# Computing the second part's S5 gate products in its state-space stage, with a third of the row steps of the gate stage placed later

## The diff under test

The second part's 16 S5 gate products move from the gate stage into the 16 units of its state-space stage, behind the product that is there. Their sigmoids (256 columns each) are kept in SBUF for four of them (room of the queries); ten are laid in one of two staging tiles and stored to DRAM (128 KB each) by a DMA of ScalarE's queue; the last two stay in the staging tiles. Behind the state-space stage two DMAs read the ten back into room that its constants held. The gate stage keeps the `w_proj_a` slabs; its row steps are 4 a turn instead of 6, so 32 in place of 48, and all constants behind it are 16 smaller. Row steps within the heads or the units could be set by two new constants, which are 0.

```diff
@@ -90,6 +90,8 @@
 TAIL = H0 + 384
 REST_EX, REST_SUMS = H0 + 256, BT + 256
 HID = (HT, E)
+ZA_STAGE = MG + KD * NP[1]
+ZA_KEPT, ZA_SPILLED = 4, 10
 OWN_SUM = E + 4096
 GATE_BUFS = BB
 LATE_SUM = UA
@@ -99,7 +101,7 @@
 S5_PAIR = 8 + KD
 PAIRS_A = S5_PAIR + 2 * (CHUNKS + 1) + 3 + 4 * KD + 2
 PAIRS_WQ = (PAIRS_A, PAIRS_A + 2 * HEADS + 2 * CHUNKS + 2 + KD + 2 + 4)
-READ_IN_B, PRODUCTS_TO_OUT = 162, 322
+READ_IN_B, PRODUCTS_TO_OUT = 162 + KD, 322
 KEYS_TURN, GT2_TURNS = (7, 4), (8, 12)
 LEAD = 24
 U_END = (128, 256, 288)
@@ -176,10 +178,12 @@
     return older[-1] if older else None
 
 
-AFTER_S5 = 0
+IN_HEADS = 0
+IN_UNIT = 0
+AFTER_S5 = IN_HEADS + IN_UNIT * NB * CHUNKS
 AFTER_POOL = AFTER_S5 + 8
 AFTER_PB = AFTER_POOL + 16
-AFTER_ZA = AFTER_PB + 48
+AFTER_ZA = AFTER_PB + 32
 AFTER_OUT = AFTER_ZA + 32
 AFTER_LATE = AFTER_OUT + 40
 AFTER_HOTS = AFTER_LATE + 32
@@ -200,7 +204,7 @@
 assert FOLD_AT < FOLDED[0]
 BUFFER_OF, BUFFER_USES, BUFFER_BEFORE = [], [], []
 for _n in range(STEPS_END + LAST_STEPS):
-    _open = [0, 1, 2] + ([3, 4] if _n >= AFTER_HOTS else []) + ([5] if _n < U_END[2] else [])
+    _open = [0, 1, 2] + ([3, 4] if _n >= AFTER_HOTS else []) + ([5] if AFTER_S5 <= _n < U_END[2] else [])
     _last = {_r: max([_k for _k in range(_n) if BUFFER_OF[_k] == _r], default=None) for _r in _open}
     _r = min(_open, key=lambda r: (-1, r) if _last[r] is None else (_last[r], r))
     BUFFER_OF.append(_r)
@@ -290,6 +296,18 @@
 
         def sig(p, j):
             return V(PH + NP[p] * (2 + j), NP[p])
+
+        za_stage = [V(ZA_STAGE + TP * j, TP) for j in range(2)]
+        za_spilled = ((CT, 0, KW), (US, KW, ZA_SPILLED))
+
+        def za_gate(m):
+
+            n = m - ZA_KEPT
+            if n < 0:
+                return V(QT + TP * m, TP)
+            if n >= ZA_SPILLED:
+                return za_stage[n % 2]
+            return V(CT + TP * n, TP) if n < KW else V(US + TP * (n - KW), TP)
 
         gt2P, gt2S = V(BB, D), V(CT, D)
         xa = [V(XA + D * a, D) for a in range(3)]
@@ -396,6 +414,8 @@
                     if p == 0:
                         whole(w_ada, SH2 + m)
                     whole(w_in, 2 * KD + m)
+                    if p == 1:
+                        whole(w_in, KD + m)
                 for m in range(4):
                     half(w_glu, m)
                 if p == 1:
@@ -414,10 +434,10 @@
                         whole(w_ada, SC2 + m)
                 branch_b_done = used["product_done"].n
                 for i in range(8):
-                    whole(w_in, KD + 2 * i)
                     if p == 0:
+                        whole(w_in, KD + 2 * i)
                         whole(w_ada, SC2 + 8 + i)
-                    whole(w_in, KD + 2 * i + 1)
+                        whole(w_in, KD + 2 * i + 1)
                     half(w_pa, i)
                     if p == 1 and i == 2:
                         sp.wait_ge(s["product_done"], branch_b_done)
@@ -715,6 +735,7 @@
                         else:
                             main16(hT[p])
                             next_in(c, unit)
+                            main16(hT[p])
                         s5_out(unit, L)
                 if p == 0:
                     for unit in range(NB):
@@ -762,10 +783,10 @@
                         ada()
                 pe.wait_ge(s["ya_ready"], p + 1)
                 for m in range(8):
-                    main16(hT[p])
                     if p == 0:
+                        main16(hT[p])
                         ada()
-                    main16(hT[p])
+                        main16(hT[p])
                     main8(yaT[p])
                 pe.wait_ge(s["merged_ready"], p + 1)
                 for m in range(KD):
@@ -1042,6 +1063,25 @@
                 ada(GT1 + KW + m)
             done("ub_ready")
 
+            def za_out(m):
+
+                n = m - ZA_KEPT
+                if n >= 2:
+                    act.wait_ge(za_stored[n % 2], 16 * (n // 2))
+                read(za_stage[n % 2] if n >= 0 else za_gate(m), ACT.Sigmoid)
+                if 0 <= n < ZA_SPILLED:
+                    act.wait_ge(s["acc_free"], acc.n + 2)
+                    act.dma_start(za_rows[n], za_stage[n % 2]).then_inc(za_stored[n % 2], 16)
+
+            def za_back():
+
+                act.wait_ge(s["s5_done"], 2)
+                for j in range(2):
+                    act.wait_ge(za_stored[j], 16 * (ZA_SPILLED // 2))
+                for at, lo, hi in za_spilled:
+                    act.dma_start(V3(at, hi - lo, TP), za_rows[lo:hi].rearrange("k p n -> p k n")
+                                  ).then_inc(s["za_in"], 16)
+
             def s5(p):
 
                 for c in range(CHUNKS):
@@ -1049,6 +1089,8 @@
                         if p == 0:
                             ada(SH2 + NB * c + b)
                         read(mT[p][:, NB * c + b, :], ACT.Sigmoid)
+                        if p == 1:
+                            za_out(NB * c + b)
                         if b == 2:
                             act.wait_ge(s["pair_full"], pairs.step(2))
                             if c < CHUNKS - 1:
@@ -1065,6 +1107,8 @@
                 act.wait_ge(s["y_ready"], p + 1)
                 z = V(UA, KW * NP[p])
                 fn(z, z, ACT.Gelu).then_inc(s["z_ready"], 1)
+                if p == 1:
+                    za_back()
                 for m in range(KW):
                     read(yaT[p][:, m, :], ACT.Sigmoid, bias=bgluT[:, m:m + 1])
                 done("glu_ready")
@@ -1077,12 +1121,12 @@
                     if p == 0:
                         ada(SC2 + i)
                 for i in range(8):
-                    if i > 1:
-                        act.wait_ge(s["piece_done"], pieces.n)
-                    read(sig(p, 2 * (i % 2)), ACT.Sigmoid)
                     if p == 0:
+                        if i > 1:
+                            act.wait_ge(s["piece_done"], pieces.n)
+                        read(sig(p, 2 * (i % 2)), ACT.Sigmoid)
                         ada(SC2 + 8 + i)
-                    read(sig(p, 2 * (i % 2) + 1), ACT.Sigmoid)
+                        read(sig(p, 2 * (i % 2) + 1), ACT.Sigmoid)
                     for j in range(2):
                         piece_out(p, j)
 
@@ -1625,6 +1669,8 @@
                               lambda w: w.rearrange("p (a t) -> p a t", a=NA)[:, :, L - 1]))
                         if b == 0 and c > 0:
                             outputs(uaT[p][:, :, L * c - L:L * c], L)
+                        if p == 1:
+                            steps(IN_HEADS + IN_UNIT * (NB * c + b + 1))
 
             dve.wait_ge(s["ua_ready"], 1)
             chunks(0)
@@ -1735,12 +1781,16 @@
                     gated(m, m % 2)
                     if p == 1:
                         steps(AFTER_POOL + m + 1)
+                if p == 1:
+                    dve.wait_ge(s["za_in"], 16 * len(za_spilled))
+                    dve.wait_ge(s["acc_free"], READ_IN_B)
                 for i in range(8):
-                    acc.step(2)
+                    if p == 0:
+                        acc.step(2)
                     for j in range(2):
-                        gated(2 * i + j, j, sig(p, 2 * (i % 2) + j))
+                        gated(2 * i + j, j, sig(p, 2 * (i % 2) + j) if p == 0 else za_gate(2 * i + j))
                     if p == 1:
-                        steps(AFTER_PB + 6 * (i + 1))
+                        steps(AFTER_PB + 4 * (i + 1))
                 pieces.step(32)
                 dve.wait_ge(s["piece_done"], 2 + pieces.n)
                 signal("merged_ready")
@@ -1870,6 +1920,7 @@
 
             for hd in range(HEADS):
                 head(hd, 0)
+                steps(min(hd, IN_HEADS))
             for r in range(4):
                 p4 = slice(32 * r, 32 * r + 32)
                 did(cp(ixS[p4], ids[2][p4, 32 * r:32 * r + 32]))
```

More of the change, by code:

```diff
@@ L115 @@
 onehot_ready g_made g_read h_read gate_done sum_read dense_done buf_used act_ready gelu_ready acc_ready fin_in
-fin_sum fin_row fin_out rows_made fold_read block_made block_read""".split()
+fin_sum fin_row fin_out rows_made fold_read block_made block_read za_in""".split()
 class Count:
@@ L224, in layer @@
         g_stored = [ctx.enter_context(nc.semaphore(f"g_stored{j}")) for j in range(2)]
+        za_stored = [ctx.enter_context(nc.semaphore(f"za_stored{j}")) for j in range(2)]
+        za_rows = nc.dram_tensor("za_rows", (ZA_SPILLED, P, TP), F32).ap()
         x1_rows = nc.dram_tensor("x1_rows", (3, P, D), F32).ap()
```

## The computation

```python
h = _rmsnorm(x, g1) * (1.0 + sc1) + sh1
z = h @ w_in                                    # 2048 x 6144
u_a, u_b, z_ga, z_gb = jnp.split(z, [1024, 2048, 4096], axis=-1)
y_a, s_re, s_im = _s5_branch(u_a, ...)          # state space, scan over time, then GELU and GLU with w_glu
y_b, new_buf = _pool_branch(u_b, ...)           # means over 2/4/8/16 tokens, then w_pool
merged = jax.nn.sigmoid(z_ga) * (y_a @ p_a) + jax.nn.sigmoid(z_gb) * (y_b @ p_b)
x = x + gt1 * (merged @ w_o)
h2 = _rmsnorm(x, g2) * (1.0 + sc2) + sh2
x = x + gt2 * _peer(h2, w_q, keys, u_tab, v_tab)  # 8 heads x 16 of 16,384 experts for each token
```

## Where the time went without the edit

| | before |
|---|---|
| median of three runs | 4076.47 us (4075.48 to 4081.98) |
| profiled execution | one execution apart from the comparison; span 4072.5 us, no other time of its own on the page |
| TensorE busy, weight loads | 3708.0 us (91%), 3131.3 us |
| VectorE busy | 2501.6 us (61%) |
| ScalarE, GpSimd busy | 301.4 us, 760.5 us |
| DMA moved | 1254.17 MB, mean 308 GB/s |
| chain that ended last | PE 39%, DMA 37%, DVE 19%, issue 4% |
| mean granted TensorE clock | 0.958 of full speed |

### Profiler output for the unedited kernel

One profiled execution on the slowest core, in us unless ns is written; L12 is line 12 of the kernel. 1 busy time (PEld: TensorE's weight loads), 2 busy tenths in 40 slices (PEclk: granted clock), 3 DMA queues, 4 the chain that ended last, 5 costly groups with the idle time before them and its releaser, 6 DMA issues.

```text
span 4072.5 us, 50915 instructions
## 1 busy us (share of the span) xinstructions
PE 3708.0 (91%) x21387; PEld 3131.3 (77%) x21387; DVE 2501.6 (61%) x4074; ACT 301.4 (7%) x767; POOL 760.5 (19%) x627
## 2 busy tenths in 40 slices
PE   6899799999997889969995779999998998999998
PEld 4677577777786778867884668888787887888887
DVE  3319920012489985676888867666667666666665
ACT  1010010011000010001001210000000000000000
POOL 1000000000000012242232224222323222232321
PEclk9899899999998899989997999999999999999999
DMA  9564345475342259998777889999999999999996
GB/s 327 220 252 177 127 169 187 175 258 198 136 145 99 87 230 400 421 377 329 300 310 261 289 314 421 421 421 421 418 421 416 421 421 401 421 421 421 419 403 263
DMA packets 204459, 1254.17 MB, mean 308 GB/s; under 512 B 19991, under 2 KB 53263, under 8 KB 53942
## 3 DMA queue, kind: packets, MB, share of 16 engines
q1 hardware_dynamic: 84631, 611.24, 38.7%
q0 software_dynamic: 85360, 613.98, 36.9%
q10 hardware_dynamic: 34240, 25.69, 2.0%
HBM read 1224.65 MB, written 26.54 MB: 307 GB/s over the span
## 4 chain that ended last, share of the span: by engine, by line
PE 39%; DMA 37%; DVE 19%; issue 4%; POOL 1%; ACT 0%; DVEq 0%; SPq 0%; POOLq 0%; ACTq 0%
PE banks L596 27%; DMA arena<-peer_v,arena 23%; DMA arena<-peer_u,arena 12%; PE banks L892 6%; DVE arena L1299 3%; DVE arena L1289 2%; PE banks L619 2%; PE banks L578 1%; DMA arena<-w_ada 1%; DVE arena L1961 1%; POOL arena L526 1%; PE banks L921 1%; DVE arena L1587 1%; DVE arena L1958 1%; DVE arena L1597 0%
## 5 line engine op out<-in xcount | busy, mean ns | idle before, releaser
L892 PE MATMUL banks<-arena 128*128 128x256 f32 x8192 | 1801.3, 382 | 78.5 <-DVE arena L1985 59.0
L892 PEld LDWEIGHTS banks<-arena 128*128 128x128 f32 x8192 | 1567.7, 192 | 304.4 <-issue 87.8
L596 PE MATMUL banks<-arena 128*128 128x256 f32 (+1 forms) x6432 | 1524.8, 398 | 11.5 <-DMA arena<-w_out 6.2
L596 PEld LDWEIGHTS banks<-arena 128*128 128x128 f32 x6432 | 1225.6, 192 | 276.3 <-issue 12.5
L1299 DVE SCALAR_TENSOR_TENSOR arena<-arena 128x2048 f32<-128x2048 f32 x285 | 670.1, 2351 | 384.6 <-DMA arena<-peer_v,arena 382.9
L1289 DVE SCALAR_TENSOR_TENSOR arena<-arena 128x2048 f32<-128x2048 f32 x288 | 654.5, 2291 | 231.7 <-DMA arena<-peer_u,arena 226.6
L526 POOL DMA_INDIRECT arena<-peer_u,arena x288 | 410.7, 1426 | 1921.7 <-DVE arena L1289 898.0
L526 POOL DMA_INDIRECT arena<-peer_v,arena x288 | 324.5, 1127 | 815.2 <-DVE arena L1299 739.8
L578 PE MATMUL banks<-arena 128*128 128x128 f32 (+4 forms) x413 | 73.2, 311 | 90.4 <-DVEq L1270 42.1
L1165 ACT ACTIVATE arena<-banks 128x256 f32<-128x256 f32 x128 | 48.8, 384 | 1392.4 <-PE banks L892 1392.4
L986 ACT ACTIVATE arena<-banks 128x288 f32<-128x288 f32 (+1 forms) x160 | 63.6, 398 | 1020.1 <-PE banks L596 1008.2
(11 more groups left out here) (275 smaller groups left out, 1624.5 us busy)
## 6 DMA issues: line engine op xcount, KB each, us to landing
arena<-peer_ut SPq DMA_DIRECT2D x128, 1024.0 KB, 9.3
arena<-peer_vd SPq DMA_DIRECT2D x128, 1024.0 KB, 9.1
arena<-w_ada SPq DMA_DIRECT2D x96, 1024.0 KB, 7.2
arena<-w_in SPq DMA_DIRECT2D x96, 1024.0 KB, 4.9
arena<-w_out SPq DMA_DIRECT2D x32, 1024.0 KB, 9.0
arena<-peer_wq SPq DMA_DIRECT2D x32, 1024.0 KB, 4.8
arena<-w_proj_b SPq DMA_DIRECT2D x16, 1024.0 KB, 5.1
arena<-w_proj_a SPq DMA_DIRECT2D x16, 1024.0 KB, 8.1
```

The source lines that it names most:

```text
L596: last = mm(out, w, src[:, b, :], start=k == 0, stop=k == len(blocks) - 1)
L892: last = mm(dense_out(m), slab16[j][:, k, :], rows[:, k, :], start=k == 0, stop=k == KD - 1)
```

## On the chip

The edit hardly moved the run time (+0.47%).

The changed kernel takes 4093.6 us (median of 5 runs, 4087.58 to 4109.22) against 4075.48 us before (median of 5 runs in the same comparison), a ratio of 1.0047 with a 95% interval of [1.003, 1.0065]: it is slower by about 18 us, 0.5%. The profiled execution took 4087.58 us and has a span of 4085.8 us; it is the fastest of the five.

What follows compares the result with a forecast made beforehand. It took the state-space stage as VectorE-bound, becoming TensorE-bound, and the gate and expert stages as DMA-bound. +70 - 80 + 40 = +30 us gave 4,106 us, between 4,078 and 4,132, with chance 0.85 of slower.

Steps and rivals of the forecast that it cites:

- The state-space stage goes from VectorE's limit to TensorE's: Second part's state-space stage: TensorE work per unit rises from some 11.8 to 15.7 us, making the stage 70 us longer.
- the waiting: State-space stage: a little TensorE waiting, included in the 70 us by which the stage was to grow.
- The gate stage is DMA-bound, so 32 MB less are 80 us less: Gate stage: 33.6 of 73 MB leave at 403 GB/s, 83 us less; reading back gives 3 us, so 80 less.
- The 16 rows cost 40 us in the expert stage: Expert stage, DMA-bound at 415 GB/s: the 16 moved row steps bring 16.8 MB and cost 40 us.
- The idle DMA time isn't filled: State-space stage: idle DMA time, which the change was to fill, grows as the stage lengthens; 16.8 MB return in another stage.
- The other side: Expert stage: takes up 16 rows without cost, sum -10 us, 4,066 us; no separate chance, faster overall given 0.07.
- The way of ten gates back from DRAM: Gate stage: reading 1.3 MB of stored gates back gives back 3 us of the 83 us saved.

## Looking back

### Why the prediction was right in direction and size, and where its terms were off

The main cause of the measured loss of 18 us: moving the 16 gate products into the state-space stage made it 60 us longer, because TensorE, with two products a unit, took over from VectorE as its limit; another 39 us came back in the expert stage, where the 16 row steps taken out of the gate stage had been put, and the gate stage saved only 85 us against these two.

The two costs were shown apart. With the products moved but the row steps left at six a turn, the kernel took 4105.5 us, 30 more than before: the state-space stage is as long as in the changed kernel (263.1 us), the expert stage as short as before (1655.9), and the gate stage saves only 32.5 us. With the row steps alone moved, it took 4084.1 us, 9 more than before: the state-space stage stays at 201.0 us, the expert stage is as long as in the changed kernel (1694.6), and the gate stage saves 32.8 us. So the products' move is what makes the loss; given that move, placing the row steps late took 12 us off it.

The sum was forecast as +70 - 80 + 40 = +30 us and 4,106 us; measured were +60 - 85 + 39 in the traces and 18 us in the medians. Point by point:

- **The state-space stage goes from VectorE's limit to TensorE's, at 15.7 us a unit.** Right: 15.67 us a unit, TensorE busy 241 of 249 us, its waits for VectorE's outputs down from 41.5 to 5.9 us. That TensorE, and not VectorE, is the limit is shown by putting a row step in each unit: VectorE's 36 us more cost the stage 1 us. The mis-sized term is the waiting: the forecast took 16 units of 3.9 us more, 62 us, and added some 8 us of waiting to make 70, and the stage grew by 60.3 us, with no wait between its units behind the first 5.9 us. TensorE also worked faster: the granted clock rose from 0.85 in the stage before to 0.99, where 1 is the upper level of 2.4 GHz, and the waits, behind most of which a product had taken 8.2 to 9.6 us instead of 7.2, were gone. The Trainium skill's page "TensorE: Matmul & The Clock Gate" (Part 1: The HAM clock gate) describes the lower level as the default state and activity as what releases it; the traces agree, 9.6 us at a granted clock of 0.74 behind a wait against 7.2 us at 1.00 for the same 32 matmuls.
- **The gate stage is DMA-bound, so 32 MB less are 80 us less.** Right in the sum, 84.8 us, but the step behind it, that products and rows each save by their bytes, was not, so that the sum came out is in part luck. Taking the products out alone saved 32.5 us and taking the rows out alone 32.8; only both together saved 84.8. What fills the stage is VectorE's work, most of it row steps, and its waits for their gathers: 119.2 + 59.8 of 180.9 us before, 76.9 + 20.5 of 96.1 us changed, 113.2 + 35.5 of 148.4 us with the products gone and six rows a turn. Without the products a row step takes 3.2 us instead of 3.8, and fewer rows then shorten the stage at that pace. With the rows gone and the products there, TensorE sets the pace (145 of 148 us). The DMA share alone didn't show this: it was 0.98 at 403 GB/s before, 0.98 at 397 changed and 0.96 at 377 with the products gone and six rows a turn, against 421 GB/s in the fullest slices of the expert stage. The Trainium skill's page "Perfetto Trace Analysis" (Identifying the Most-Contended Engine) warns that occupancy misleads for DMA and has the bytes moved, as a share of the memory's peak, looked at instead; the trace agrees, with a share of 0.96 at 377 GB/s and 0.98 at 406 in two stages of one kernel.
- **The 16 rows cost 40 us in the expert stage.** Right: 39.3 us in the changed kernel and 39.5 us with the rows alone moved, 2.5 us a row.
- **The idle DMA time isn't filled.** Right. That it could have been is shown: with one row step put in each unit of the lengthened state-space stage the stage is 263.0 us long against 261.8, DMA there goes from 138 to 191 GB/s, the expert stage falls from 1694.4 to 1656.5 us and the kernel to 4059.8 us, 0.4% under the kernel before.
- **The other side, that the expert stage takes up the 16 rows without cost.** Did not happen, in either kernel that placed them there.

The way of ten gates back from DRAM was given 3 us in the sum, and their store nothing. The trace shows no engine waiting for them; their cost wasn't measured by itself.

What stays open: why an added row step costs 3.3 us in the gate stage and 2.4 to 2.5 in the expert stage. In the gate stage four row buffers are open, and a gather's 9.7 us to land, a row step of 2.4 us and 1 to 2 us to issue, divided by four, make 3.3 to 3.5 us. That is an estimate, and no run with another number of buffers took it apart.

### What to carry to other kernels

Moving work out of a stage that is bound by transfers pays only what the receiving stage doesn't charge: here a stage with idle TensorE time of some 40 us was given 110 us of products (16 of 6.9 us) and became 60 us longer. Where a lengthened stage leaves engines free, VectorE and the DMA engines here, look for the work that can fill it: 16 row steps that had cost 39 us at the end of the kernel cost about 1 us there, and the loss of 18 us became a gain of 15. Two cuts of one stage don't add up when each alone uncovers another limit (32.5 and 32.8 us alone, 84.8 together), so the pair has to be timed as a pair.

### What the runs showed of the hardware that was not expected

- Sixteen products were added to the state-space stage, 16 x 6.9 = 110 us at the full clock, but TensorE's busy time in it rose only from 158.8 us (1268 to 1470, before) to 253.3 us (1266 to 1527, changed), by 94.5 us: some 16 us came back, while the granted clock in these stretches rose from 0.85 to 0.98 and the mean time of a product's matmul fell from 417 to 383 ns.
- A gather of 1 MB lands 9.7 us (median) after its issue in the gate stage with six rows a turn, and 20.7 us in a stretch of the expert stage (2,500 to 3,000 us of that kernel), yet an added row costs less in the second (2.4 us against 3.3). The time to land alone didn't tell the cost of a row.
